# First products of a hybrid encoder block on x with channels in rows, the norm's roots applied behind them

## The chip, the cores and the metric

One core of a Trainium2 chip. The metric is the device time of one execution in microseconds, from the core's own records; the profile is of one such execution. TensorE multiplies, VectorE (DVE), ScalarE (ACT) and GpSimd (POOL) work on tiles in SBUF (GpSimd reads and writes SBUF alone, the others PSUM too), and SP issues most DMAs. All engines run their own queues in order and wait for each other by semaphores.

## What is computed

A block on x of 512 tokens by 1024 channels, float32, cut here to its first part:

```python
h = rmsnorm(x, norm1_g)                 # x * rsqrt(mean(x*x) + eps) * g
proj = h @ w_in                         # 1024 x 3488
q_a, kv_a, k_rope = proj[:, :256], proj[:, 256:384], proj[:, 384:416]
lru_x, lru_y, gate_logits = proj[:, 416:928], proj[:, 928:1440], proj[:, 1440:]
```

lru_x goes through a convolution of 4 taps along the tokens, two gates (products of 128 by 128 blocks) and a scan in both directions; q_a, kv_a and k_rope go through norms and into 8 heads of attention; both results are gated, merged, projected, added to x, and a SwiGLU network and a last norm follow.

## The kernel before

Every product of two float32 matrices is made of three products: each operand is split into a high half (a ScalarE copy to a shorter format) and a low half (VectorE: the operand less its high half), and `product` (lines 471 to 475) adds high by low, low by high and high by high in PSUM. Weights come by DMA into two slots `raw[0]` and `raw[1]`, two tiles a slot, and `split_hi` (ScalarE, L297) and `split_lo` (VectorE, L310) write them into four slots of `w_hi` and `w_lo`. `w_ready` counts tiles that are split, `w_used` tiles that TensorE is done with; a split waits until its slot's former tile is used, and SP issues the load of a pair (`load`, L480) when the pair that held the slot is split. All queues are written out by hand in one order of tiles: T_X (4 tiles of lru_x columns), T_A (4 tiles of the 416 columns of q_a, kv_a and k_rope, each with two of the eight channel tiles), T_G0 (gate weights of the LRU, forward), T_Y (4 tiles of lru_y), T_V, T_G1, the tiles of the heads, and so on.

The opening. SP loads x by tiles of tokens (2 x 0.5 MB), the first 1 MB of lru_x weights, the other half of x, the other 1 MB (L491 to L501), then eight small rows of parameters (L504 to L513). For each half of the tokens ScalarE squares and sums x, VectorE and ScalarE make the root with one step of refinement (`refine`, L1075), VectorE scales x by it (L1125), TensorE turns it in 16 transposes (`transpose_half`, L1614), ScalarE writes the high half of hT with the gain (`norm_hi`, L704) and VectorE the low half (`norm_lo`, L1099). Four column tiles of lru_x are then made of products 256 tokens wide, half by half of the tokens (`norm_and_tiles`, L1637, `half_tile`, L1625). 30 transposes of a unit matrix go ahead of everything (L1652).

Behind it: ScalarE copies each lru_x tile out of PSUM (L738), VectorE runs the four taps on it (L1143 to L1151) and splits one A tile after each (L1152); TensorE does the A tiles (L1658 to L1670) into banks 4 to 7, the gates (`lru_gates`, L1672), whose second part needs banks that VectorE has emptied by copying pa (L1165), and T_Y tiles (L1696), after the second of which it turns the normed pa (L1700 to L1705). On VectorE the copies of pa are followed by the decay rates (18 small steps, L1170 to L1182), the norms of pa and the low halves of T_Y+2, T_Y+3 and T_V (L1206). On ScalarE the copies are followed by sigmoids and squares of pa, a root (L764), sigmoids again (L765) and the same three high halves (L766).

## Time and profile before

| | us |
|---|---|
| median of 3 runs | 678.21 (677.44 to 678.53) |
| the profiled execution | 677.54 |
| its span, first to last instruction | 675.7 |
| TensorE busy | 662.6 (98%) |
| VectorE, ScalarE, GpSimd busy | 531.1, 403.0, 73.0 |

Times in the profile count from the first instruction. A busy matmul is not one at its peak, since matmuls overlap: what one costs is read from the starts of those that follow it. A line of a timeline gives start, length, engine, line of the code, output<-inputs, shape and count, and in brackets how long the engine had been idle before and for whom it waited. PE is TensorE's multiplications, PEld its loading of weights, SPq and ACTq the issuing of DMAs.

### The profile page before, as it was taken

What the parts mean: (1) busy time and instruction counts of PE and PEld (TensorE: products, weight loads), DVE (VectorE), ACT (ScalarE), POOL (GpSimd) and SP (SyncE); (2) the same over time, 40 slices, a digit from 0 to 9 for tenths busy, and PEclk for the clock granted to TensorE, in tenths of its full rate; (3) what the DMA queues carried; (4) which work ended last, traced back from release to release, by engine and by line L of the source; (5) the groups of instructions that cost most, each with busy time, mean ns of one, the idle gap of its engine ahead of it and who ended that gap; (6) DMA issues with size and microseconds to landing.
All of it is one profiled execution on the core that took longest, in us unless ns stands there. A gap on an engine that the chain in (4) does not pass through costs nothing.

```text
span 675.7 us, 10962 instructions
## 1 busy us (share of the span) xinstructions
PE 662.6 (98%) x4006; PEld 592.5 (88%) x4006; DVE 531.1 (79%) x846; ACT 403.0 (60%) x677; POOL 73.0 (11%) x72
## 2 busy tenths in 40 slices
PE   7999999999999999999999999999999999999995
PEld 6998888888888878888899999999999998888884
DVE  5686648788888886873679997888777769899896
ACT  6537678788777874232565644455554455556574
POOL 0000401110222200000000000000000003314240
PEclk9999999999999999999999999999999999999999
DMA  7333202222222326334062444422444317999903
GB/s 252 121 102 102 73 11 68 68 72 68 63 71 69 120 68 236 107 125 125 10 174 67 127 125 126 120 70 64 120 124 125 124 47 173 240 273 174 169 1 124
DMA packets 83314, 75.94 MB, mean 112 GB/s; under 512 B 6415, under 2 KB 67022, under 8 KB 83278
## 3 DMA queue, kind: packets, MB, share of 16 engines
q1 hardware_dynamic: 77246, 63.93, 31.6%
q0 software_dynamic: 6016, 11.54, 9.7%
q8 instruction: 21, 0.34, 0.2%
q14 instruction: 15, 0.12, 0.1%
q10 hardware_dynamic: 16, 0.00, 0.0%
HBM read 73.37 MB, written 2.10 MB: 112 GB/s over the span
## 4 chain that ended last, share of the span: by engine, by line
PE 90%; DVE 4%; DMA 3%; ACT 1%; issue 1%; SPq 0%; DVEq 0%
PE ps L473 15%; PE ps L475 15%; PE ps L474 15%; PE ps L1883 10%; PE ps L1886 10%; PE ps L1885 10%; PE ps L1956 4%; PE ps L1960 4%; PE ps L1958 4%; DMA scr<-in_w_ffn_down_dram 2%; PE ps L1792 2%; PE ps L1742 1%; DMA raw<-in_w_in_dram 1%; PE ps L1739 1%; DVE w_lo L1379 1%; PE ps L1621 1%
## 5 line engine op out<-in xcount | busy, mean ns | idle before, releaser
L473 PE MATMUL ps<-hT_hi,w_lo 128*128 128x512 f32 (+1 forms) x288 | 100.3, 348 | 1.9 <-DVE hT_lo L1106 1.4
L475 PE MATMUL ps<-hT_hi,w_hi 128*128 128x512 f32 (+1 forms) x288 | 98.6, 342 | 0.0
L474 PE MATMUL ps<-hT_lo,w_hi 128*128 128x512 f32 (+1 forms) x288 | 98.6, 342 | 0.0
L317 DVE TENSOR_TENSOR w_lo<-raw,w_hi 128x1024 fp32r<-128x1024 f32 (+3 forms) x55 | 64.3, 1173 | 34.0 <-ACT w_hi L307 32.7
L1883 PE MATMUL ps<-f_hi,w_lo 128*128 128x256 f32 x320 | 90.7, 283 | 0.0
L1885 PE MATMUL ps<-f_lo,w_hi 128*128 128x256 f32 x320 | 90.6, 283 | 0.0
L1886 PE MATMUL ps<-f_hi,w_hi 128*128 128x256 f32 x320 | 90.6, 283 | 0.0
L307 ACT ACTIVATE w_hi<-raw 128x1024 fp32r<-128x1024 f32 (+3 forms) x55 | 53.7, 985 | 38.7 <-PE ps L475 36.5
L942 ACT ACTIVATE w_hi<-scr 128x1024 fp32r<-128x1024 f32 x50 | 51.9, 1056 | 37.3 <-PE ps L1886 32.9
L1886 PE MATMUL ps<-hT_hi,w_hi 128*128 128x256 f32 x240 | 68.0, 283 | 0.0
L1883 PE MATMUL ps<-hT_hi,w_lo 128*128 128x256 f32 x240 | 68.0, 283 | 0.0
L1885 PE MATMUL ps<-hT_lo,w_hi 128*128 128x256 f32 x240 | 68.0, 283 | 0.0
L1415 DVE TENSOR_TENSOR w_lo<-scr,w_hi 128x1024 fp32r<-128x1024 f32 x50 | 59.5, 1221 | 6.0 <-ACT w_hi L942 5.7
L473 PEld LDWEIGHTS ps<-hT_hi,w_lo 128*128 128x128 f32 x288 | 54.5, 189 | 9.4 <-DVE w_lo L317 2.4
L1883 PEld LDWEIGHTS ps<-f_hi,w_lo 128*128 128x128 f32 x320 | 61.5, 192 | 0.1
L1886 PEld LDWEIGHTS ps<-f_hi,w_hi 128*128 128x128 f32 x320 | 61.5, 192 | 0.0
L1885 PEld LDWEIGHTS ps<-f_lo,w_hi 128*128 128x128 f32 x320 | 61.5, 192 | 0.0
L1956 PE MATMUL ps<-w_hi,f_lo 128*128 128x512 f32 x154 | 60.2, 391 | 0.3 <-DVE f_lo L1374 0.2
L475 PEld LDWEIGHTS ps<-hT_hi,w_hi 128*128 128x128 f32 x288 | 54.5, 189 | 6.3
L1960 PE MATMUL ps<-w_hi,f_hi 128*128 128x512 f32 x154 | 60.0, 389 | 0.0
L1958 PE MATMUL ps<-w_lo,f_hi 128*128 128x512 f32 x154 | 60.0, 389 | 0.0
L474 PEld LDWEIGHTS ps<-hT_lo,w_hi 128*128 128x128 f32 x288 | 54.6, 190 | 6.0
(215 smaller groups left out, 1561.0 us busy)
## 6 DMA issues: line engine op xcount, KB each, us to landing
raw<-in_w_in_dram SPq DMA_DIRECT2D x12, 1024.0 KB
raw<-in_w_ffn_gate_dram SPq DMA_DIRECT2D x12, 512.0 KB, 4.8
raw<-in_w_ffn_up_dram SPq DMA_DIRECT2D x12, 512.0 KB, 5.1
raw<-in_w_ffn_down_dram POOLq DMA_DIRECT2D x12, 512.0 KB, 9.8
scr<-in_w_ffn_down_dram SPq DMA_DIRECT2D x11, 512.0 KB, 8.0
scr<-in_w_ffn_gate_dram SPq DMA_DIRECT2D x10, 512.0 KB, 5.2
scr<-in_w_ffn_up_dram SPq DMA_DIRECT2D x10, 512.0 KB, 6.0
raw<-in_w_out_dram SPq DMA_DIRECT2D x4, 1024.0 KB
```

The costliest lines, as they stand in the source:

```text
L307: last = nc.scalar.activation(split_view(w_hi, kind, t0 % 4), raw_view(kind, t0 // 2 % 2, t0 % 2), ACT.Copy)
L317: last = nc.vector.tensor_tensor(split_view(w_lo, kind, t0 % 4), raw_view(kind, t0 // 2 % 2, t0 % 2), split_view(w_hi, kind, t0 % 4).bitca ...
L473: nc.tensor.matmul(dst, l_lo, r_hi, start=start, stop=False)
L474: nc.tensor.matmul(dst, l_hi, r_lo, start=False, stop=False)
L475: return nc.tensor.matmul(dst, l_hi, r_hi, start=False, stop=stop)
L1415: nc.vector.tensor_tensor(st_split(w_lo, tile), st_source(par, tile), st_split(w_hi, tile).bitcast(F32), ALU.subtract).then_inc(w_ready, 1)
L1883: nc.tensor.matmul(dst, wl[:, k, :], x_hi[:, k, :], start=start and k == 0, stop=False, skip_group_check=True)
L1885: nc.tensor.matmul(dst, wh[:, k, :], x_lo[:, k, :], start=False, stop=False, skip_group_check=True)
L1886: last = nc.tensor.matmul(dst, wh[:, k, :], x_hi[:, k, :], start=False, stop=k == 3, skip_group_check=True)
L1956: nc.tensor.matmul(dst, f_lo[:, n % 8, tok], w_hi[:, n % 4, col], start=first, stop=False, skip_group_check=True)
L1958: nc.tensor.matmul(dst, f_hi[:, n % 8, tok], w_lo[:, n % 4, col], start=False, stop=False, skip_group_check=True)
L1960: last = nc.tensor.matmul(dst, f_hi[:, n % 8, tok], w_hi[:, n % 4, col], start=False, stop=end, skip_group_check=True)
```

## The change

x is handed over a second time, transposed (channels in rows: `x_t`), so that a tile of channels needs no transposes. SP loads it channel tile by channel tile, in turns with the matching rows of the lru_x weights. The first products run on x times the gain, without the roots: four channel tiles for all four column tiles, then column tile by column tile the other four. ScalarE squares x, GpSimd adds the eight squares, TensorE turns the sums so that VectorE can reduce them to a sum for each token, the roots are refined and turned into a row over tokens (`root_row`), and VectorE multiplies lru_x by the row as it moves it out of PSUM. The A tiles too run on x without roots, which come in with the copies of pa. GpSimd multiplies x by the row (`x_rooted`), and hT is written once more, high half and low half, for T_Y and all that follow. Products are 512 tokens wide. The diff, cut to its core (the old opening is in the code above):

```diff
+        root_row = store[:, 21, :]
+        def x_rooted(k):
+            return scr[:, k if k < 4 else 4 + k, :]
...
+            def load_x(n, k0, count):
+                sync.dma_start(x_ch[:, k0:k0 + count, :], x_t_v[:, k0:k0 + count, :]).then_inc(x_in[n], 16)
+            def load_wx(k0, count, done, inc=16):
+                dst = raw[:, k0 // 4, 512 * (k0 % 4):512 * (k0 % 4) + 512 * count].rearrange("p (k n) -> p k n", k=count)
+                sync.dma_start(dst, w_in_v[:, k0:k0 + count, C_LX:C_LX + W]).then_inc(done, inc)
+            load_x(0, 0, 1)
+            load_wx(0, 1, wx_in[0])
+            load_x(1, 1, 1)
+            load_wx(1, 1, wx_in[1])
+            load_x(2, 2, 2)
+            load_wx(2, 2, raw_in[0], PAIR_INC)
+            load_x(3, 4, 2)
+            load_wx(4, 2, wx_in[2])
+            load_x(4, 6, 2)
+            load_wx(6, 2, raw_in[1], PAIR_INC)
             def row_load(r, src):
                 sync.dma_start(rows[r:r + src.shape[0], :], src).then_inc(prm_in, 16)
...
+            for k in range(1, KD):
+                pool.wait_ge(sq_ready, k + 1)
+                if k > 1:
+                    pool.wait_ge(sq_sum, k - 1)
+                nc.gpsimd.tensor_tensor(squares[:, 0, :], squares[:, 0, :], squares[:, k, :], ALU.add).then_inc(sq_sum, 1)
+            pool.wait_ge(row_ready, 1)
+            for k in range(KD):
+                nc.gpsimd.tensor_tensor(x_rooted(k), x_ch[:, k, :], root_row, ALU.mult).then_inc(rooted, 1)
...
+            def x_hi(k):
+                act.wait_ge(x_in[k if k < 2 else 1 + k // 2], 16)
+                nc.scalar.activation(hT_hi[:, k, :], x_ch[:, k, :], ACT.Copy,
+                                     scale=prm[:, ROW_G1 + k:ROW_G1 + k + 1]).then_inc(h_half, 1)
+            def square(k):
+                nc.scalar.activation(squares[:, k, :], x_ch[:, k, :], ACT.Square, scale=float(D) ** -0.5).then_inc(sq_ready, 1)
+            for k in range(2):
+                x_hi(k)
+                act.wait_ge(wx_in[k], 16)
+                nc.scalar.activation(w_hi[:, 0, 512 * k:512 * k + 512], raw[:, 0, 512 * k:512 * k + 512],
+                                     ACT.Copy).then_inc(w_half if k else wx_half, 1)
+            square(0)
+            square(1)
+            for g in range(1, 4):
+                x_hi(2 * g)
+                if g == 2:
+                    act.wait_ge(wx_in[2], 16)
+                else:
+                    act.wait_ge(raw_in[g // 2], PAIR_INC)
+                nc.scalar.activation(w_hi[:, g, :], raw[:, g // 2, 1024 * (g % 2):1024 * (g % 2) + 1024],
+                                     ACT.Copy).then_inc(w_half, 1)
+                x_hi(2 * g + 1)
+                square(2 * g)
+                square(2 * g + 1)
+            act.wait_ge(rms_ready, 2)
+            nc.scalar.activation(rstd[:, 0, 0:NT], rms[:, 0, 0:NT], ACT.Sqrt).then_inc(rstd_ready, 2)
+            split_hi(act, T_A)
+            act.wait_ge(row_turned, 1)
+            nc.scalar.activation(root_row, ps[:, 6, :], ACT.Copy).then_inc(row_ready, 1)
+            split_hi(act, T_A + 1)
             act.wait_ge(lam_neg, 1)
             nc.scalar.activation(sp[:, 1, :], sp[:, 0, :], ACT.Exp).then_inc(lam_exp, 1)
-            act.wait_ge(s_pad, 1)
-            for n in range(NB):
-                tile_used(act, T_X + n)
-                nc.scalar.activation(xp[:, n, LEFT:LEFT + SEQ], ps[:, n, :], ACT.Copy).then_inc(xp_ready, 1)
-                split_hi(act, T_A + n)
+            def h_hi(k):
+                act.wait_ge(rooted, k + 1)
+                tile_used(act, T_A + k // 2)
+                nc.scalar.activation(hT_hi[:, k, :], x_rooted(k), ACT.Copy,
+                                     scale=prm[:, ROW_G1 + k:ROW_G1 + k + 1]).then_inc(h_half, 1)
             for n in range(NB):
                 act.wait_ge(xc_full, n + 1)
                 nc.scalar.activation(f_hi[:, FXC + n, :], xc[:, n, :], ACT.Copy).then_inc(xc_half, 1)
-                if n == 0:
+                if n < 2:
+                    split_hi(act, T_A + 2 + n)
+                if n == 2:
                     split_hi(act, T_G0)
-                if n in (2, 3):
-                    split_hi(act, T_Y + n - 2)
+                    h_hi(0)
+                    h_hi(1)
+                if n == 3:
+                    h_hi(2)
+                    h_hi(3)
+                    split_hi(act, T_Y)
+            h_hi(4)
+            h_hi(5)
+            split_hi(act, T_Y + 1)
+            h_hi(6)
+            h_hi(7)
...
+            def x_lo(k):
+                dve.wait_ge(h_half, k + 1)
+                nc.vector.scalar_tensor_tensor(hT_lo[:, k, :], x_ch[:, k, :], prm[:, ROW_G1 + k:ROW_G1 + k + 1],
+                                               hT_hi[:, k, :].bitcast(F32), ALU.mult, ALU.subtract).then_inc(h_ready, 1)
+            for k in range(2):
+                if k:
+                    dve.wait_ge(w_half, 1)
+                else:
+                    dve.wait_ge(wx_half, 1)
+                nc.vector.tensor_tensor(w_lo[:, 0, 512 * k:512 * k + 512], raw[:, 0, 512 * k:512 * k + 512],
+                                        w_hi[:, 0, 512 * k:512 * k + 512].bitcast(F32), ALU.subtract).then_inc(
+                                            w_ready if k else wx_ready, 1)
+                x_lo(k)
+            for g in range(1, 4):
+                split_lo(dve, T_X + g)
+                x_lo(2 * g)
+                x_lo(2 * g + 1)
+            dve.wait_ge(ss_turned, 1)
+            link(nc.vector.reduce_sum(ssq[:, 0, 0:NT], ps[:, 5, :].rearrange("p (t n) -> p t n", t=NT), AX_X))
+            link(nc.vector.tensor_scalar(mse[:, 0, 0:NT], ssq[:, 0, 0:NT], EPS, None, ALU.add))
+            nc.vector.reciprocal(rms[:, 0, 0:NT], mse[:, 0, 0:NT]).then_inc(rms_ready, 2)
+            refine(0, 0, NT, 2, done=root_ready)
+            nc.vector.sem_inc(ssq_ready, 4)
+            dve.wait_ge(row_ready, 1)
+            dve.wait_ge(s_pad, 1)
+                if n < NB - 1:
+                    dve.wait_ge(lx_done, n + 1)
+                else:
+                    tile_used(dve, T_X + n)
+                nc.vector.tensor_tensor(xp[:, n, LEFT:LEFT + SEQ], ps[:, n, :], root_row, ALU.mult).then_inc(xp_ready, 1)
...
                                         ALU.subtract).then_inc(xc_ready, 1)
-                if n == 0:
+                if n == 2:
                     split_lo(dve, T_G0)
-                if n in (2, 3):
-                    split_lo(dve, T_Y + n - 2)
+                if n == 3:
+                    split_lo(dve, T_Y)
             for t in range(NT):
+                if t == 2:
+                    split_lo(dve, T_Y + 1)
                 a_done_wait(dve, t)
-                nc.vector.tensor_copy(pa[:, t, 0:CA], ps[:, 4 + t, 0:CA]).then_inc(pa_ready, 1)
+                nc.vector.tensor_scalar(pa[:, t, 0:CA], ps[:, 4 + t, 0:CA], rstd[:, 0, t:t + 1], None,
+                                        ALU.mult).then_inc(pa_ready, 1)
+            for k in range(KD):
+                dve.wait_ge(h_half, KD + k + 1)
+                nc.vector.scalar_tensor_tensor(hT_lo[:, k, :], x_rooted(k), prm[:, ROW_G1 + k:ROW_G1 + k + 1],
+                                               hT_hi[:, k, :].bitcast(F32), ALU.mult, ALU.subtract).then_inc(h_ready, 1)
...
         @block.tensor
         def _(pe):
-            def cols_tile(t0, dt, bank, ks=range(KD)):
+            def cols_tile(t0, dt, bank, ks=range(KD), with_roots=False):
                 wh = split_view(w_hi, "cols", t0 % 4)
                 wl = split_view(w_lo, "cols", t0 % 4)
                 if 0 in ks:
                     pe.wait_ge(w_ready, dt + t0 + 1)
                 for k in ks:
+                    if with_roots:
+                        pe.wait_ge(h_ready, KD + k + 1)
                     last = product(ps[:, bank, :], wh[:, k, :], wl[:, k, :], hT_hi[:, k, :], hT_lo[:, k, :],
                                    k == 0, k == KD - 1)
                 return last
...
-            for n in range(30):
+            for n in range(12):
...
+            def lx_matmul(k, n, x_part, w_part, start, stop):
+                return nc.tensor.matmul(ps[:, n, :], w_part[:, k // 2, 512 * (k % 2) + P * n:512 * (k % 2) + P * n + P],
+                                        x_part[:, k, :], start=start, stop=stop, skip_group_check=True)
+            for k in range(4):
+                if k < 1:
+                    pe.wait_ge(wx_half, 1)
+                else:
+                    pe.wait_ge(w_half, k // 2 + 1)
+                pe.wait_ge(h_half, k + 1)
+                for n in range(NB):
+                    lx_matmul(k, n, hT_hi, w_hi, not k, False)
+                if k < 1:
+                    pe.wait_ge(wx_ready, 1)
+                else:
+                    pe.wait_ge(w_ready, k // 2 + 1)
+                for n in range(NB):
+                    lx_matmul(k, n, hT_hi, w_lo, False, False)
+                pe.wait_ge(h_ready, k + 1)
+                for n in range(NB):
+                    last = lx_matmul(k, n, hT_lo, w_hi, False, False)
+                if k % 2:
+                    used(last)
+            pe.wait_ge(prm_in, 16 * 8)
+            nc.tensor.transpose(ps[:, 7, 0:N_ROWS], rows[0:N_ROWS, :], ident[0:N_ROWS, 0:N_ROWS]).then_inc(prm_t, 1)
+            for n in range(NB):
+                for k in range(4, KD):
+                    if not n:
+                        pe.wait_ge(w_ready, k // 2 + 1)
+                        pe.wait_ge(h_ready, k + 1)
+                    lx_matmul(k, n, hT_hi, w_lo, False, False)
+                    lx_matmul(k, n, hT_lo, w_hi, False, False)
+                    last = lx_matmul(k, n, hT_hi, w_hi, False, k == KD - 1)
+                if n < NB - 1:
+                    last.then_inc(lx_done, 1)
+                else:
+                    used(last, 2)
+                if n == 0:
+                    pe.wait_ge(sq_sum, KD - 1)
+                    for t in range(NT):
+                        ins = nc.tensor.transpose(ps[:, 5, P * t:P * t + P], squares[:, 0, P * t:P * t + P], ident[:, :])
+                    ins.then_inc(ss_turned, 1)
+                if n == 1:
+                    pe.wait_ge(root_ready, 1)
+                    for t in range(NT):
+                        ins = nc.tensor.transpose(ps[:, 6, P * t:P * t + P],
+                                                  rstd[:, 0, t:t + 1].to_broadcast([P, P]), ident[:, :])
+                    ins.then_inc(row_turned, 1)
+            pe.wait_ge(row_ready, 1)
...
+                if m == 0:
+                    used(cols_tile(T_Y + m, 0, m, with_roots=True))
+                else:
+                    used(cols_tile(T_Y + m, 0, m))
...
```

## Rows read from the trace of the kernel before

**Rows 1.** The page, chain that ended last: its shares by engine.

```profile
PE 90%; DVE 4%; DMA 3%; ACT 1%; issue 1%; SPq 0%; DVEq 0%
```

**Rows 2.** The chain in order of time, opening: start, us, what.

```profile
1.67 7.29 DMA raw<-in_w_in_dram
8.97 1.07 ACT w_hi L307
10.07 1.23 DVE w_lo L317
11.29 3.14 DVE hT_lo L1106 x8
```

**Rows 3.** Timeline of TensorE: the first instruction of each stage.

```profile
11.83 0.36 PE L473 MATMUL ps<-hT_hi,w_lo 128*128 128x256 f32 x1 [1.25 <-DVE hT_lo L1106]
...
37.99 0.35 PE L473 MATMUL ps<-w_hi,hT_lo 128*128 128x416 f32 x1
...
56.11 0.40 PE L473 MATMUL ps<-f_hi,w_lo 128*128 128x512 f32 x1
...
62.05 0.39 PE L473 MATMUL ps<-hT_hi,w_lo 128*128 128x512 f32 x1
...
72.94 1.91 PE L1704 MATMUL ps<-ident,store 128*128 128x128 f32 x16
74.60 0.48 PE L473 MATMUL ps<-hT_hi,w_lo 128*128 128x512 f32 x1
```

**Rows 4.** Windows: stretch, length, engines' busy time (instructions), granted clock, DMA share, GB/s.

```profile
2.00:13.60 11.60, 9.29 (x61) 8.88 (x62) 6.86 (x20) 7.56 (x17) 0.00 (x0) 1.00 1.02 361
46.70:50.30 3.60, 3.60 (x21) 3.59 (x21) 1.91 (x3) 0.00 (x0) 0.00 (x0) 1.00 1.00 294
...
60.00:75.00 15.00, 15.00 (x76) 12.65 (x75) 12.48 (x46) 12.82 (x31) 5.81 (x4) 1.00 0.18 49
```

**Rows 5.** Timeline of ScalarE.

```profile
43.78 1.14 ACT L742 ACTIVATE f_hi<-store 128x512 fp32r<-128x512 f32 x2
...
57.38 1.28 ACT L755 ACT_TABLE_LOAD   x1
58.68 2.42 ACT L755 ACTIVATE xt<-ps,prm 128x512 f32<-128x512 f32 x4
```

**Rows 6.** Timelines of GpSimd and VectorE where both work on large tiles.

```profile
69.19 7.46 POOL L617 TENSOR_TENSOR xt<-xt,store 128x512 f32<-128x512 f32 x4 [67.62 <-ACT xt L755]
70.09 5.41 DVE L317 TENSOR_TENSOR w_lo<-raw,w_hi 128x1024 fp32r<-128x1024 f32 x3 [1.76 <-ACT w_hi L307]
...
112.16 1.29 POOL L623 TENSOR_TENSOR store<-store,scr 128x512 f32<-128x512 f32 x1 [14.99 <-ACT scr L840]
112.54 1.29 DVE L1281 TENSOR_TENSOR f_lo<-ps,f_hi 128x512 fp32r<-128x512 f32 x2 [1.20 <-ACT f_hi L836]
...
195.62 1.29 POOL L648 TENSOR_TENSOR xt<-xt,scr  x1 [6.14 <-DVE xt L1299]
196.67 0.27 DVE L1259 TENSOR_SCALAR nbias<-mx 128x2 f32<-128x2 f32 x1
```

**Rows 7.** Timeline of VectorE: taps, and the first and last of the decay rates.

```profile
30.55 0.55 DVE L1143 TENSOR_SCALAR store<-store,prm 128x512 f32<-128x512 f32 x1 [0.77 <-ACT store L738]
31.13 2.33 DVE L1146 SCALAR_TENSOR_TENSOR store<-store,prm 128x512 f32<-128x512 f32 x3
...
34.31 0.55 DVE L1143 TENSOR_SCALAR store<-store,prm 128x512 f32<-128x512 f32 x1
...
60.53 0.17 DVE L1171 TENSOR_SCALAR sp<-sp 128x8 f32<-128x8 f32 x1
...
63.88 0.37 DVE L1069 TENSOR_SCALAR mse<-ssq 128x4 f32<-128x4 f32 x2
```

**Rows 8.** Timeline of SP: it issues the T_Y loads.

```profile
45.70 2.13 SPq L483 DMA_DIRECT2D raw<-in_w_in_dram  x2
```

**Rows 9.** Line 1653, warm-up: weight loads, ns min/median/max, first and last start in us.

```profile
L1653 PEld LDWEIGHTS ps<-ident x30: 140/230/231, 2.8 to 7.8; 128*128 128x128 f32 x30
```

More of the change, by code:

```diff
@@ L181, in build @@
         gate_21 = scr[:, 17, 0:256]
-        x_in = [sem(f"x_in{t}") for t in range(NT)]
+        x_in = [sem(f"x_in{n}") for n in range(5)]
+        wx_in = [sem(f"wx_in{n}") for n in range(3)]
+        wx_half, wx_ready = sem("wx_half"), sem("wx_ready")
+        sq_ready, sq_sum, ss_turned, root_ready, row_turned, row_ready, rooted, lx_done = (
+            sem("sq_ready"), sem("sq_sum"), sem("ss_turned"), sem("root_ready"), sem("row_turned"), sem("row_ready"),
+            sem("rooted"), sem("lx_done"))
         x_back = sem("x_back")
@@ L274, in kind_of @@
         def kind_of(t):
-            if t < T_A or T_Y <= t < T_V:
+            if t < T_A:
+                return "plain"
+            if T_Y <= t < T_V:
                 return "cols"
@@ L1635, in half_tile @@
                 return last
-            def norm_and_tiles(src, count, base, t0, bank, h_sem):
-                for j in range(4):
-                    half_tile(t0 + j, bank + j, 0, h_sem if not j else None)
-                    if j == 1:
-                        transpose_half(src, count, 1, base)
-                for j in range(4):
-                    used(half_tile(t0 + j, bank + j, 1, h_sem if not j else None))
-                    if j == 0:
-                        pe.wait_ge(prm_in, 16 * 8)
-                        nc.tensor.transpose(ps[:, 7, 0:N_ROWS], rows[0:N_ROWS, :],
-                                            ident[0:N_ROWS, 0:N_ROWS]).then_inc(prm_t, 1)
@@ L1995 @@
     tab_q, tab_k = rope_constants()
[L1996 removed]
+    for name, a in [(n, inputs[n]) for n in _INS] + [("rope_q", tab_q), ("rope_k", tab_k),
+                                                         ("x_t", np.asarray(inputs["x"])[0].T)]:
         a = np.ascontiguousarray(a)
```

65 lines of the change are left out of this document (9 added, 56 removed).

## The prediction, made before the changed kernel was run

> **What bounds the kernel now.** I read the chain that ended last first: TensorE holds 90% of it [rows 1], so the kernel gets shorter only where TensorE starts earlier or stops waiting. The chain in order of time shows the one long wait: the first 1 MB of weights lands at 8.97 us, ScalarE and VectorE split it, VectorE makes eight low halves of h, and the first product starts at 11.83 [rows 2, 3]. Until then the DMA engines are full: 361 GB/s at a share of 1.02 over 2.0 to 13.6 us [rows 4]. The TensorE timeline then gives the marks that I steer by [rows 3]: lru_x products from 11.83, the 96 products of the A tiles from 37.99 to 56.11 (4.53 us a tile), lru gates from 56.11, the first T_Y tile at 62.05, transposes of pa at 72.94, tile T_Y+2 at 74.60. From 60 to 75 us TensorE is busy 15.00 of 15.00 us [rows 4], so **whatever the change gains or loses is read at the start of T_Y+2**, and passes to the end.
>
> **The change part by part.** Times are on the clock of the profiled execution (677.54 us; 0.67 under the median of 678.21).
>
> *Arrivals.* The same 4.2 MB come in, in another order. In before 2.1 MB had been ordered when the weights landed at 8.97 [rows 2]; now 2.1 MB are ordered with channels 0 to 3 complete, so I put these at 9.0, and the other 2.1 MB at 361 GB/s [rows 4], 5.8 us, at 14.8. Channels 0 and 1 come about 3.5 to 6 us (0.26 MB apiece), so products start near 5, 7 us earlier than now. The A loads are issued at the second split pair, near 11, and land by 17 behind the rest; nobody asks for them before 26. Removed: 18 of the 30 warm-up transposes (the remaining 12 reach to about 5.5), 32 transposes of x, two rms chains, four scalings; 16 transposes take 1.75 to 1.9 us [rows 3]. Products 512 wide cost 0.227 us (48 from 62.05 to 72.94 [rows 3]), so 96 take 21.8. Were TensorE alone the limit, the A tiles would begin some 8 us early. It isn't.
>
> *Who feeds the products.* ScalarE from 9.0 on: five x halves, three splits and six squares, at 0.55 (second of two 512-wide copies, 1.14 less 0.6 [rows 5]) and 1.0: last square 18.1; this is not the end. The sum of squares is seven GpSimd additions of 128x512, both inputs in SBUF; VectorE meanwhile makes the low halves, also from two SBUF inputs. What such a pair does to each other is in [rows 6]: from 69.19 four GpSimd multiplications and three VectorE subtractions (two 1024 wide, one 512) ran **one after another in turn**, 7.46 us in all, a subtraction taking 1.8 us on average where it takes 1.23 alone [rows 2]. Four of 1.15, two of 1.08 and one of 0.55 make this. With a VectorE input in PSUM there is no wait: at 112.54 two subtractions took their 1.29 beside a GpSimd one. So from 10.05 (first 1024-wide split) three splits (1.08), six x_lo (0.55) and six additions (1.15) take turns: 3.2+3.3+6.9 = 13.4, last x_lo at 23.5. TensorE, which waits for it in the first column block, has that block at 24.3, turns the sums (4 transposes, 0.44) by 24.7, does the second block (12 products, 2.75) by 27.5; VectorE and ScalarE need for reduction, root and refinement 0.7 and eight small steps of 0.2 (17 such take 3.35 [rows 7]), 27.0, hidden under the block. Transposes of the roots, 0.6, and the 0.6 copy of the row: root_row stands at R = 28.7. Bounds: 24.6 if nobody took turns (last square 18.1, two additions, then the same 4.4 us), 30.5 if the loads come 1.5 to 2 us later. I take 28.7, since [rows 6] shows this very kind of pair.
>
> *Convolution.* VectorE now also moves lru_x out of PSUM (in before ScalarE did): 0.65 more in each turn of four, whose period was 3.76 (30.55 to 34.31 [rows 7]): 4.4 a turn, 17.5 for four. Behind VectorE's new wait for root_row stand all taps and the splits of the A tiles, and TensorE waits for these. With it start eight GpSimd multiplications (x times root_row), which wait for the same root_row. Three taps and the split read two SBUF inputs. The first tap is a TENSOR_SCALAR; [rows 6] has a small one at 196.67 that took 0.27 and ended, like the GpSimd operation of 195.62, at 196.9, where such an operation takes 0.17 [rows 7], so I let it wait too. Taking turns at 1.15 for each GpSimd operation, the four turns end at R+9.1, +15.9, +20.3 and +24.7; GpSimd is done at +13.6. Lower bound 17.5, upper 26.7 (all eight operations in the way, 1.15 each). I take 24.7: it is what alternation gives. Let X be the end of the last A split: X = 28.7+24.7 = 53.4. In before it was 45.7, when SP issued the load that waits for it [rows 8]. If the first tap did not wait, X would be 1.0 earlier. The Trainium skill, page "SBUF — State Buffer", section "Who interferes with whom", counts tensor_scalar in its two-port mode among the operations that block GpSimd; by it X is 53.4, without it 52.4, and no row shows the 512-wide form beside GpSimd.
>
> *From X to T_Y+2.* Here the order of the queues decides. The SP queue issues the T_Y weights when the last A split is made, as now [rows 8]; 1 MB begins to flow 1.0 us later and takes 3.6 [rows 4], landed X+5.0. Then, in a row: high half of T_Y (1.05), h_hi twice (1.15), high half of T_Y+1 (1.05), its low half (1.2; VectorE has it ahead of the third copy of pa), two copies of pa (1.1), eight low halves of the rooted h (0.6 each, 5.0), the decay chain behind them (3.35 [rows 7]), mean and inverse (0.6), root (0.3), table load (1.28), four sigmoids (2.4 [rows 5]), high half of T_Y+2 (1.05) and low half (1.4 beside GpSimd): 26.0. New in this chain are the eight low halves, and T_Y+1's low half ahead of the last two copies of pa. In before X to T_Y+2 was 74.6 - 45.7 = 28.9, filled by TensorE's own work. TensorE's own way is shorter: A tiles to X+4.5, gates with their waits for pa to X+11.4, two T_Y tiles to X+22.4, transposes 24.2. So it stands 1.8 us ahead of T_Y+2, for the weights. Uncertain by -1.5 to +1.
>
> *Sum.* T_Y+2 starts at 53.4+26.0 = 79.4 in place of 74.60: +4.8 us, 682.3 on the profiled clock, 683.0 by the median. Costed at nothing: the rooting on GpSimd itself (done at R+13.6, ScalarE takes its first result near R+20); the row of parameters, whose eight small loads now stand behind ten larger ones in SP's queue and which TensorE wants after four channel tiles, near 16.6 (the last eight products behind the low half of tile 3, 14.5; if it were 3 us late, x_lo of tile 5, at 20, would still be later); ScalarE's root at once for four columns; the exponent's table load, 1.28, on a ScalarE that then waits for taps; the gate weights (issued at the second A split, R+15.9, used past R+20). Behind T_Y+2 nothing is late: value products come 11 us after it.
>
> **Rivals.**
> (1) *Faster: the turns are not taken in the convolution.* VectorE's taps wait for their own predecessor each time, and GpSimd might slip into these gaps at no cost. Then X = 28.7+17.5 = 46.2, T_Y+2 at 72.2: -2.4, 675.8. With none in the opening either, R = 24.6, X = 42.1, T_Y+2 at 68.1: -6.5, 671.7. For it: the gaps exist; against: [rows 6], and a GpSimd operation (1.3) is longer than any gap. It decides at X = 48.6, that is when the eight operations cost VectorE less than 2.4 us.
> (2) *No change.* The eight operations cost 1 to 4 us, or the tail is 24.5 and R 27: 677 to 679.5. For it: two of the eight lie beside the move out of PSUM.
> (3) *Slower still: TensorE's clock.* Before the first A tile TensorE has nothing to do from 33.5 (fourth block) to 37.8, and it has gaps of 1 to 2 us earlier. The warm-up shows two speeds: weight loads of 230 ns, then 140 [rows 9], while the granted clock reads 1.00 in both [rows 4]. If it goes back, one slow A tile (up to 4.5 us) is covered by the 1.8 us of lead and the waits for pa; a second adds 3.7: 686.7. The Trainium skill, "TensorE: Matmul & The Clock Gate", part 1, says that an idle TensorE falls back to the lower of two clocks, 1.2 of 2.4 GHz; by that alone nothing up to that price is added, and no row here shows a fall back.
>
> **How the numbers follow.** Forecast, R 27.5 to 30.5 and turns taken: 0.58, 680.5 to 685.5. No change: 0.13. Faster: 0.22 (0.15 for 675.8, 0.07 for 671.7). Slower still: 0.07. 0.2% is 1.36 us, about what a measurement of this kernel can tell from no change. Faster 0.22, same 0.13, slower 0.65. Both signs are held, but most is on one side; the forecast's own range is 680.5 to 685.5. The range for 8 in 10 goes down to 675.0, to take in the first faster case with its 0.8 us for arrivals, and up to 686.0; left out are the 671.7 case, most of the clock case and tails, 0.17.
>
> **What would show it.** Right: the GpSimd additions of squares and x times root_row alternating with VectorE's, each longer than 1.3 and the taps above 0.78 while they run; root_row near 28.7; last A split near 53; TensorE idle for some 4 us ahead of the first A tile and for 1 to 2 us ahead of T_Y+2. Wrong: taps of 0.75 beside running multiplications (rival 1), T_Y+2 earlier than 74.6, or slow weight loads in the A tiles (rival 3).

## The result, and the profile after

| | before | after |
|---|---|---|
| median of 4 runs each | 677.99 us | 686.15 us (685.43 to 687.13) |
| ratio, 95% interval | | 1.0121 (1.0104 to 1.0139) |
| profiled execution, its span | 677.54, 675.7 us | 686.61, 684.8 us |
| root_row read first by VectorE (R) | | 32.12 |
| last A split done (X), read at VectorE's next instruction | 45.59 | 56.21 |
| first product of T_Y+2 | 74.60 | 83.15 |

The change costs 1.2%. The forecast was 683.0, 675.0 to 686.0: the side and the mechanism came out, the size lay 3.15 us too low, just beyond the range. From T_Y+2 to the end of the span it is 601.1 us before and 601.65 after, so the loss stands almost whole at that mark (+8.55). SP issues the T_Y loads 0.11 us behind X in both (45.70 in [rows 8], 56.32).

The page's chain that ended last, by engine; [rows 1] gave TensorE 90%:

```profile
PE 76%; DVE 10%; issue 6%; DMA 4%; ACT 2%; POOL 1%; SPq 0%; DVEq 0%; POOLq 0%; ACTq 0%
```

TensorE's timeline of after (start, length, operation, in brackets the idle time before it), answering to [rows 3]:

```profile
5.50 2.06 PE L1728 MATMUL ps<-hT_hi,w_hi 128*128 128x512 f32 x4
...
19.47 0.47 PE L1728 MATMUL ps<-hT_hi,w_lo 128*128 128x512 f32 x1 [1.40 <-DVE hT_lo L1179]
...
21.16 0.47 PE L1728 MATMUL ps<-hT_hi,w_lo 128*128 128x512 f32 x1 [0.75 <-DVE hT_lo L1179]
...
21.69 0.53 PE L1728 MATMUL ps<-hT_hi,w_hi 128*128 128x512 f32 x1
24.04 0.77 PE L1728 MATMUL ps<-hT_hi,w_lo 128*128 128x512 f32 x1 [1.82 <-DVE hT_lo L1179]
...
26.74 1.05 PE L1768 MATMUL ps<-ident,scr 128*128 128x128 f32 x4
...
40.95 0.43 PE L490 MATMUL ps<-w_hi,hT_lo 128*128 128x416 f32 x1 [4.01 <-DVE w_lo L334]
...
80.47 1.97 PE L1827 MATMUL ps<-ident,store 128*128 128x128 f32 x16 [0.93 <-DVE store L1286]
83.15 0.47 PE L490 MATMUL ps<-hT_hi,w_lo 128*128 128x512 f32 x1 [0.71 <-DVE w_lo L334]
```

Products start 6.3 us earlier than before (5.50 for 11.83), and the first A tile 3 us later (40.95 for 37.99). In between TensorE waits for VectorE each time. Windows of after (length, busy time of PE, weight loads, DVE, ACT, POOL, granted clock, DMA share, GB/s) show something else in the same stretch:

```profile
20.00:22.00 2.00, 1.25 (x5) 0.48 (x3) 2.00 (x2) 0.00 (x0) 1.86 (x2) 0.95 0.00 0
22.00:28.00 6.00, 4.18 (x12) 3.23 (x12) 3.02 (x6) 0.00 (x0) 0.15 (x1) 0.50 0.59 192
28.00:30.00 2.00, 2.00 (x9) 1.62 (x8) 1.42 (x7) 0.89 (x2) 0.00 (x0) 0.85 0.07 24
...
42.00:46.00 4.00, 4.00 (x15) 3.86 (x14) 3.90 (x4) 0.00 (x0) 3.06 (x2) 0.57 0.00 0
```

The granted clock is 0.50, the lower of the two levels (1.2 GHz), from 22 to 28 us, and the mean of 0.57 shows it again in the first A tile; in [rows 4] it never left 1.00. Its mean of 0.95 from 20 to 22 means 0.2 us at the lower level, so it fell near 21.8, within the product of 21.69, ahead of the gap of 1.82 and behind those of 1.40 and 0.75. Now the two engines that share large tiles, as [rows 6] showed them: GpSimd's additions and multiplications, then VectorE in the first turn of the convolution, the first tap of the second, the taps of the third and the instruction that marks X:

```profile
15.08 7.07 POOL L652 TENSOR_TENSOR scr<-scr 128x512 f32<-128x512 f32 x4 [0.21 <-ACT scr L754]
32.17 12.89 POOL L655 TENSOR_TENSOR scr<-xt,store 128x512 f32<-128x512 f32 x8 [10.02 <-ACT store L781]
```

```profile
32.12 0.69 DVE L1216 TENSOR_TENSOR store<-ps,store 128x512 f32<-128x512 f32 x1 [2.01 <-ACT store L781]
32.85 0.89 DVE L1219 TENSOR_SCALAR store<-store,prm 128x512 f32<-128x512 f32 x1
33.78 5.02 DVE L1222 SCALAR_TENSOR_TENSOR store<-store,prm 128x512 f32<-128x512 f32 x3
38.72 2.08 DVE L334 TENSOR_TENSOR w_lo<-raw,w_hi 128x832 fp32r<-128x832 f32 x1
...
41.45 0.79 DVE L1219 TENSOR_SCALAR store<-store,prm 128x512 f32<-128x512 f32 x1
...
47.96 0.55 DVE L1219 TENSOR_SCALAR store<-store,prm 128x512 f32<-128x512 f32 x1
48.55 2.33 DVE L1222 SCALAR_TENSOR_TENSOR store<-store,prm 128x512 f32<-128x512 f32 x3
...
56.21 1.89 DVE L1231 TENSOR_TENSOR f_lo<-store,f_hi 128x512 fp32r<-128x512 f32 x3
```

Three taps take 5.02 us while GpSimd multiplies and 2.33 when it is done (45.06), as in [rows 7]; the split 2.08 instead of 1.02. The move out of PSUM keeps its 0.69. GpSimd pays too: 1.6 to 1.8 us an operation, where 1.29 is its time alone [rows 6]. In the opening the groups of VectorE (count, busy time, mean ns) show the same:

```profile
L1179 DVE SCALAR_TENSOR_TENSOR hT_lo<-xt,prm,hT_hi 128x512 fp32r<-128x512 f32 x7 | 9.2, 1344 | 0.0
L334 DVE TENSOR_TENSOR w_lo<-raw,w_hi 128x1024 fp32r<-128x1024 f32 x3 | 5.8, 1946 | 1.8 <-ACT w_hi L770 1.8
```

### The profile page after: what moved, and what is told of

Its sections match the earlier page's. It is cut to its first block, busy times and chain, and to the rows that moved or that the text cites. A ratio compares the mean times of both kernels' runs of the same rounds, so it can differ in the third digit from the quotient of the medians.

```text
span 684.8 us, 10714 instructions
## 1 busy us (share of the span) xinstructions
PE 662.6 (97%) x3868; PEld 585.0 (85%) x3868; DVE 547.1 (80%) x839; ACT 405.9 (59%) x674; POOL 96.8 (14%) x87
## 4 chain that ended last, share of the span: by engine, by line
PE 76%; DVE 10%; issue 6%; DMA 4%; ACT 2%; POOL 1%; SPq 0%; DVEq 0%; POOLq 0%; ACTq 0%
PE ps L490 12%; PE ps L492 12%; PE ps L491 12%; PE ps L2006 8%; PE ps L2009 8%; PE ps L2008 8%; PE ps L2079 4%; PE ps L2083 4%; PE ps L2081 4%; DVE w_lo L334 2%; DMA scr<-in_w_ffn_down_dram 2%; DVE store L1222 2%; PE ps L1915 2%; DMA raw<-in_w_in_dram 2%; DVE hT_lo L1179 1%
## 5 line engine op out<-in xcount | busy, mean ns | idle before, releaser
L334 DVE TENSOR_TENSOR w_lo<-raw,w_hi 128x1024 fp32r<-128x1024 f32 (+3 forms) x54 | 66.4, 1232 | 29.1 <-ACT w_hi L324 26.1
L490 PE MATMUL ps<-hT_hi,w_lo 128*128 128x512 f32 (+1 forms) x224 | 81.6, 364 | 0.9 <-DVE w_lo L334 0.7
L492 PE MATMUL ps<-hT_hi,w_hi 128*128 128x512 f32 (+1 forms) x224 | 80.5, 359 | 0.0
L491 PE MATMUL ps<-hT_lo,w_hi 128*128 128x512 f32 (+1 forms) x224 | 80.4, 359 | 0.0
L324 ACT ACTIVATE w_hi<-raw 128x1024 fp32r<-128x1024 f32 (+3 forms) x51 | 49.5, 977 | 28.6 <-PE ps L492 23.9
L696 POOL DMA_DIRECT2D raw<-in_w_ffn_down_dram x12 | 14.6, 1215 | 345.1 <-DVE w_lo L1461 345.1
L490 PEld LDWEIGHTS ps<-hT_hi,w_lo 128*128 128x128 f32 x224 | 42.3, 189 | 8.2 <-issue 1.5
L492 PEld LDWEIGHTS ps<-hT_hi,w_hi 128*128 128x128 f32 x224 | 42.3, 189 | 6.3
```

The source lines that it names most:

```text
L334: last = nc.vector.tensor_tensor(split_view(w_lo, kind, t0 % 4), raw_view(kind, t0 // 2 % 2, t0 % 2), split_view(w_hi, kind, t0 % 4).bitca ...
L490: nc.tensor.matmul(dst, l_lo, r_hi, start=start, stop=False)
L491: nc.tensor.matmul(dst, l_hi, r_lo, start=False, stop=False)
L492: return nc.tensor.matmul(dst, l_hi, r_hi, start=False, stop=stop)
```

## The experiments

All changed kernels start from the kernel after, but for the last. Each was timed in five rounds (5 to 12 executions) beside the kernel before, whose median was 678.18 (e1 to e4), 677.76 (e5 to e9), 677.68 (e10, e11) and 677.93 (e12, e13). These four groups ran on four chips, and their medians of the kernel before differ by up to 0.5 us, so differences across groups are no finer than that. Marks in us, from the profiled execution of each, while medians are those of all executions:

| run | R | X | X-R | T_Y+2 | T_Y+2 - X | median | ratio to before, 95% |
|---|---|---|---|---|---|---|---|
| after | 32.12 | 56.21 | 24.1 | 83.15 | 26.9 | 686.15 | 1.0121 (1.0104 to 1.0139) |
| e1_no_root_mult | 32.25 | 50.19 | 17.9 | 77.04 | 26.9 | 679.87 | 1.0020 (1.0010 to 1.0031) |
| e2_no_square_add | 24.97 | 49.06 | 24.1 | 76.16 | 27.1 | 679.50 | 1.0017 (1.0008 to 1.0026) |
| e3_pe_busy | 29.86 | 53.94 | 24.1 | 82.17 | 28.2 | 685.28 | 1.0105 (1.0087 to 1.0122) |
| e4_decay_early | 31.88 | 55.97 | 24.1 | 80.93 | 25.0 | 684.19 | 1.0086 (1.0073 to 1.0099) |
| e5_root_held | 32.46 | 50.39 | 17.9 | 80.75 | 30.4 | 683.51 | 1.0081 (1.0066 to 1.0096) |
| e7_no_gpsimd | 25.52 | 43.45 | 17.9 | 70.16 | 26.7 | 672.93 | 0.9925 (0.9912 to 0.9939) |
| e8_adds_on_dve | 27.24 | 51.31 | 24.1 | 78.11 | 26.8 | 681.06 | 1.0044 (1.0031 to 1.0058) |
| e9_adds_held_decay | 26.06 | 43.99 | 17.9 | 78.17 | 34.2 | 681.36 | 1.0055 (1.0042 to 1.0069) |
| e10_all_on_dve | 27.26 | 45.20 | 17.9 | 74.42 | 29.2 | 678.46 | 1.0005 (0.9995 to 1.0015) |
| e11_busy_decay_late | 31.42 | 55.50 | 24.1 | 80.20 | 24.7 | 681.92 | 1.0057 (1.0043 to 1.0071) |
| e12_sig_first | 27.11 | 45.05 | 17.9 | 72.10 | 27.1 | 674.50 | 0.9944 (0.9931 to 0.9958) |

**Without the eight multiplications** (e1). h reads the squares instead.

```diff
-            pool.wait_ge(row_ready, 1)
-            for k in range(KD):
-                nc.gpsimd.tensor_tensor(x_rooted(k), x_ch[:, k, :], root_row, ALU.mult).then_inc(rooted, 1)
...
```

> GpSimd's eight multiplications of x by the root row are left out; h is then made of the squares, so the roots are missing from what follows (work left out: eight multiplications of 128x512). Theory (GpSimd and VectorE take turns in the convolution): the taps fall to 0.75 us each, the first tap to 0.55, the convolution from root_row to the end of the last A split goes from 24.1 to about 17.5 us, T_Y+2 starts some 6.6 us earlier (near 76.5), and the time is about 679.6 us. Rival A (the turns are covered, the tail waits for something else, the weight load or TensorE): T_Y+2 stays near 83 and the time within 1 us of 686.1. Rival B (what rules is the late root row, not the convolution): the convolution shortens but less than 2 us of it reaches the end.

VectorE's convolution in this run, by groups:

```profile
L1218 DVE SCALAR_TENSOR_TENSOR store<-store,prm 128x512 f32<-128x512 f32 x12 | 9.0, 752 | 0.4
L334 DVE TENSOR_TENSOR w_lo<-raw,w_hi 128x832 fp32r<-128x832 f32 x4 | 4.1, 1020 | 0.0
```

Theory, in size: taps 0.75, X-R 17.9, and 6.28 us off the median. All of the turns in the convolution reach the end.

**Without the seven additions** (e2): GpSimd's loop of additions is out.

```diff
...
-                    pe.wait_ge(sq_sum, KD - 1)
+                    pe.wait_ge(sq_ready, KD)
```

> GpSimd's seven additions of squares are left out; the root row is made of the first tile of channels alone (work left out: seven additions of 128x512). Theory (the additions slow VectorE's splits by turns, and these hold back the first block and the root): the hT_lo splits take 0.75 us instead of 1.7 to 1.8 and w_lo 1.22 instead of 2.3, the last hT_lo ends near 19 instead of 24.5, root_row ends near 24.8 instead of 32.1, the convolution keeps its 24 us, and the time is about 679 us (7 less). Part of these 7 is the fallen TensorE clock: by the theory the gaps of PE between 18 and 24 shrink and the clock is granted at 1.00 throughout. Rival A (the first block waits for the transfers and ScalarE's work, which end at 18.7 either way): root_row not before 29, time above 683. Rival B (the clock falls all the same): products 0.43 us apart somewhere between 18 and 27, time near 681.

VectorE's groups in the opening, and the windows:

```profile
L1174 DVE SCALAR_TENSOR_TENSOR hT_lo<-xt,prm,hT_hi 128x512 fp32r<-128x512 f32 x7 | 5.0, 746 | 0.0
L334 DVE TENSOR_TENSOR w_lo<-raw,w_hi 128x1024 fp32r<-128x1024 f32 x3 | 3.7, 1225 | 3.0 <-ACT w_hi L765 3.0
```

```profile
20.00:24.00 4.00, 4.00 (x22) 3.27 (x21) 1.70 (x7) 0.99 (x2) 0.00 (x0) 1.00 0.77 287
24.00:30.00 6.00, 5.77 (x27) 4.47 (x25) 4.92 (x4) 2.88 (x4) 4.98 (x4) 1.00 0.00 0
```

R comes 7.15 us earlier, and 6.65 of this is in the median. Without GpSimd's part VectorE even waits for ScalarE (3.0 us ahead of the splits, 1.8 in the kernel after); its last hT_lo ends at 19.55 instead of 24.56, which is 5.0 of the 7.15, and the other 2.15 lie behind it, where the clock now stays at 1.00. That the late splits brought the fall about fits this profile; e3 and e11 show that it does not follow from the gaps every time.

**TensorE kept busy in the gaps** (e3).

```diff
+                        for _ in range((6, 3, 9, 0)[k - 4]):
+                            nc.tensor.transpose(ps[:, 6, 0:P], ident[:, :], ident[:, :])
                         pe.wait_ge(w_ready, k // 2 + 1)
                         pe.wait_ge(h_ready, k + 1)
```

> Eighteen transposes of the identity into a bank that is not used yet stand ahead of the waits for channel tiles 4, 5 and 6 (6, 3 and 9 of them), so that TensorE is busy where it idled 1.40, 0.75 and 1.82 us; nothing is left out. Theory (the clock fell because of the gaps, and cost the step to the root row 1.5 to 2.5 us): granted clock 1.00 from 20 to 30, products 0.23 us apart from 24, first block ends near 25.3 instead of 26.74, root_row near 30 instead of 32.1, time 684 to 684.7. Rival A (the fallen clock is covered by other waits): clock up, root_row earlier by under 0.5, time 686. Rival B (the fall comes from something other than TensorE's gaps): clock still 0.50 between 22 and 28, time 686 or a little more.

Windows of this run, to be held against those of the kernel after:

```profile
20.00:22.00 2.00, 1.92 (x12) 1.52 (x12) 2.00 (x1) 0.00 (x0) 1.86 (x2) 1.00 0.00 0
22.00:28.00 6.00, 4.07 (x20) 3.37 (x21) 4.15 (x11) 0.68 (x2) 1.23 (x1) 1.00 0.62 199
```

In the profiled execution the clock stayed up and R fell by 2.26, of which 0.1 is an earlier last hT_lo (24.45 for 24.56): the fallen clock is some 2.15 us of R, the same as in e2. The transposes did not fill the last gap: TensorE still idled 1.97 us ahead of the product of 23.93. The median fell by 0.87 only, and six runs spread from 683.76 to 687.18. In the profile ScalarE began to split T_Y 6.75 us after the load's issue, 1.3 later than in the kernel after. So this run shows the price in R, not at the end.

**Gaps and decay chain** (e11): the same transposes, and the chain moved down.

```diff
                 nc.vector.tensor_copy(val[:, t, :], ps[:, 4 + t, :]).then_inc(v_ready, 1)
+            dve.wait_ge(lam_exp, 1)
...
```

> Nothing is left out; the eighteen transposes that keep TensorE busy in the first block's gaps, and the decay chain behind the copies of the value projections. It is to settle how much of the fallen clock reaches the end: in the first run with the transposes the root row came 2.3 us earlier in the profile, but the median fell by 0.9 only, with the load of T_Y landing 1.3 us later after its issue. Theory (the 2.3 reach the end, that landing was chance): 2.3 and the 2.0 of the moved chain, about 681.9, root_row near 29.8, T_Y's split on ScalarE 5.3 to 5.6 us after the last A split. Rival (the load or TensorE takes it back each time): 683.3 or more, with T_Y's split on ScalarE over 6.3 us behind the last A split.

The median, 681.92, is the theory's, but the profiled execution (683.49) is not its witness: there the clock fell in spite of the transposes, and R was 31.42. TensorE's timeline and the windows:

```profile
20.82 1.14 PE L1758 MATMUL ps<-ident 128*128 128x128 f32 x9
23.94 0.68 PE L1729 MATMUL ps<-hT_hi,w_lo 128*128 128x512 f32 x1 [1.98 <-DVE hT_lo L1179]
```

```profile
22.00:26.00 4.00, 2.06 (x5) 1.72 (x6) 2.75 (x5) 0.00 (x0) 1.25 (x1) 0.75 0.66 200
26.00:28.00 2.00, 2.00 (x9) 1.62 (x9) 0.37 (x1) 0.00 (x0) 0.00 (x0) 0.64 0.55 198
```

The nine transposes lasted 1.14 us and left a gap of 1.98, and the clock fell near its end. But e3 had the same transposes and a gap of 1.97, TensorE's starts up to there agree within 0.3 us, and its clock stayed at 1.00; so these gaps alone do not decide, and what does stays open. The other four executions, 681.58 to 682.08, had a mean granted clock of 0.995 to 0.996, this one 0.993. That the clock there falls in some executions of one kernel and not in others fits both runs and their spread; it was seen in two profiles, not shown for the rest.

**Decay chain in VectorE's wait** (e4): its 18 small operations moved up.

```diff
                 if n == 3:
+                    dve.wait_ge(lam_exp, 1)
...
                     split_lo(dve, T_Y)
```

> VectorE's chain for the decay (18 small operations, 3.3 us at 72.70 to 75.98) is moved ahead of the split of tile T_Y, where VectorE waited 3.05 us (59.8 to 62.88); nothing is left out. Theory (from the end of the last A split on, VectorE's stream sets the start of T_Y+2, so what stands in it ahead of the roots of the next norm counts in full): split of T_Y ends near 64.1 to 64.4 instead of 64.0, T_Y+2 starts 2.8 to 3.2 us earlier, time near 683.1. Rival A (the tail is TensorE's own, or ScalarE's sigmoids and table loads): T_Y+2 moves by under 1 us, time 685.2 to 686.2.

2.0 us of 3.3 come back in the median. The transposes before T_Y+2 start at 79.26 with no idle time on TensorE ahead of them: behind VectorE's stream TensorE itself stood next, as the prediction's lead of 1.8 us said.

**Multiplications held back** (e5); ScalarE's first two splits of h stand one step later as well.

```diff
             pool.wait_ge(row_ready, 1)
+            pool.wait_ge(xc_full, NB)
...
```

> Nothing is left out; GpSimd's eight multiplications of x by the root row wait until the convolution's last block is done (and ScalarE's first two splits of h stand behind the split of the last convolved block). Theory (the turns of the two engines are what the convolution costs more): taps 0.75 us throughout, convolution 17.5 instead of 24.1, the multiplications then run beside VectorE's next 12 us, of which some 3 were idle, and make these 0.5 to 2 us longer, because h_lo needs the last of them: 680 to 681.5 us. Rival A (the turns are only moved): the multiplications cost behind the convolution what they cost in it, because the next products wait for h: 684.5 to 686. Rival B: no loss at all behind the convolution, as where they were left out: 679.9.

GpSimd, then VectorE behind X in this run:

```profile
49.68 15.40 POOL L656 TENSOR_TENSOR scr<-xt,store 128x512 f32<-128x512 f32 x8 [26.68 <-DVE store L1223]
```

```profile
50.39 5.18 DVE L1232 TENSOR_TENSOR f_lo<-store,f_hi 128x512 fp32r<-128x512 f32 x3
55.49 2.28 DVE L334 TENSOR_TENSOR w_lo<-raw,w_hi 128x1024 fp32r<-128x1024 f32 x1
```

X is 5.8 us earlier, T_Y+2 only 2.4, the median 2.6: between theory and rival A. More than half of the turns moved: three subtractions took 5.18 for 1.89 in the kernel after, and TensorE idled 2.34 us, up to the end of the split behind them.

**Neither part of GpSimd** (e7): the diffs of e1 and e2 together.

> Both of GpSimd's parts are left out: the additions of squares and the multiplications by the root row (work left out: seven additions and eight multiplications of 128x512; the root comes from the first tile of channels and h is made of squares). Theory (two delays in series on one chain, each by the turns of GpSimd and VectorE): the two gains, 6.3 and 6.65 against 686.15, add up to 13, T_Y+2 starts near 70, time near 673.2. Rival (another engine is next: TensorE's own products, or the transfers, stand just behind the chain): the second gain is partly lost, 675 to 678; TensorE would then show no idle time ahead of the transposes before T_Y+2.

13.2 us less, for 6.28 + 6.65 = 12.9 apart: two costs in series on one chain. Without them the reordering itself is worth 0.75% (0.9925) against the kernel before, with work left out.

**Additions on VectorE** (e8).

```diff
+            def square_add(k):
+                dve.wait_ge(sq_ready, k + 1)
...
+                nc.vector.tensor_tensor(squares[:, 0, :], squares[:, 0, :], squares[:, k, :], ALU.add).then_inc(sq_sum, 1)
...
```

> Nothing is left out; the seven additions of squares go from GpSimd to VectorE, between its splits. Theory (beside GpSimd's additions the splits take twice their time, and a gap of VectorE ahead of 10.7 and 0.67 us ahead of two weight splits is free): 7 additions of 0.69 us cost VectorE 4.8 us, of which about 2 lie in idle time, the last hT_lo ends near 21, the last addition near 22.4, root_row ends near 27 instead of 32.1, time near 681. Rival A (the additions cost as much on VectorE as beside it): root_row near 31 or later, 685 to 686. Rival B (the clock falls in the gaps that VectorE's later splits leave): root_row 28 to 29, granted clock under 1.00 between 20 and 28, 682 to 683.

R 27.24 and 681.06, as the theory said: seven additions on a busy VectorE cost less than seven on an idle GpSimd beside it. Of the 4.9 us of R, 3.3 are the last hT_lo (21.28 for 24.56). Most of the rest is the clock, which in this profile stayed at 1.00 from 14 to 30 us, so the gain is not that of the turns alone.

**Three edits together** (e9): the diffs of e8, e5 and e4.

> Nothing is left out; three edits together: the additions of squares on VectorE, the multiplications by the root row held back until the convolution is done, the decay chain ahead of the split of T_Y. Theory (three separate costs of one chain): the gains add up, some 5, 5 and 2 us off 686.15, about 674, which would be below the kernel before at 678.2. Rival A (the held multiplications and the moved decay chain compete for the same idle time of VectorE): 676 to 677. Rival B (behind the shortened chain TensorE or the transfers rule, as in the kernel before): 677.5 to 678.5.

A miss by 7 us. X is 12.2 us earlier than in the kernel after, and 7.2 of these are lost again. VectorE's first instructions behind X and the decay chain, now both beside GpSimd's late multiplications (43.29 to 56.68), and the windows behind them:

```profile
43.99 5.18 DVE L1236 TENSOR_TENSOR f_lo<-store,f_hi 128x512 fp32r<-128x512 f32 x3
...
52.98 1.24 DVE L1243 TENSOR_SCALAR sp<-sp 128x8 f32<-128x8 f32 x1
54.26 0.20 DVE L1244 RECIPROCAL sp<-sp 128x8 f32<-128x8 f32 x1
54.49 0.98 DVE L1245 TENSOR_TENSOR sp<-sp 128x8 f32<-128x8 f32 x1
55.51 1.20 DVE L1246 TENSOR_TENSOR sp<-sp 128x8 f32<-128x8 f32 x1
```

```profile
57.00:61.00 4.00, 0.00 (x0) 0.00 (x0) 3.66 (x16) 3.97 (x6) 0.00 (x0) 0.61 0.00 0
61.00:66.00 5.00, 4.99 (x14) 3.99 (x15) 5.00 (x8) 4.28 (x18) 0.00 (x0) 0.63 0.41 119
```

The larger part is that of e5: four subtractions and a split take 9.1 us (43.99 to 53.06) where they took 3.6 in the kernel after. Then three operations of eight columns, 0.17 us alone, take some 1 us each beside GpSimd, while the reciprocal between them takes 0.20 as in the kernel after, and the chain needs 6.2 us for 3.3. The split of T_Y and the copies of pa behind them come late, TensorE idles 5.14 us ahead of 61.02, and then runs 5 us at 0.63.

**Everything on VectorE** (e10): the diff of e8, the chain as in e11, and the multiplications in VectorE's stream; ScalarE's splits of h stand later to match (one ahead of the split of T_Y, two ahead of that of T_Y+1, five behind it).

```diff
+            def root_mult(k):
+                nc.vector.tensor_tensor(x_rooted(k), x_ch[:, k, :], root_row, ALU.mult).then_inc(rooted, 1)
...
+                    for k in range(4):
+                        root_mult(k)
                     split_lo(dve, T_Y)
...
```

> Nothing is left out. VectorE does the additions of squares (as in the run that moved them alone) and also the eight multiplications by the root row, four of them in its wait ahead of the split of T_Y, two ahead of the split of T_Y+1, two ahead of h_lo; GpSimd does none. The decay chain goes behind the copies of the value projections, where VectorE waits about 5 us. Theory (what was lost is lost to turns of the two engines, so that the same work in VectorE's own stream costs its plain 0.69 us and fills idle time): last A split near 44, the multiplications add 5.5 us of which 2.8 lie in idle time, T_Y+2 near 72 to 73, time 674.5 to 676.5, below the kernel before. Rival A (VectorE's stream grows as much as the turns had cost): 679 to 681. Rival B (TensorE's clock falls in the gap that the later h leaves ahead of T_Y, as in the run with the three edits): granted clock under 1.00 between 50 and 70, 677 to 680.

T_Y+2 stands where it stood before (74.42 for 74.60), and the time is that of before, in the range of rival B; but the clock was at 1.00 from 50 to 70 us in the profile. The missing 2 us, in the timelines of ScalarE and TensorE:

```profile
58.33 1.33 ACT L782 ACTIVATE hT_hi<-scr,prm 128x512 fp32r<-128x512 f32 x2 [2.12 <-DVE scr L1228]
59.69 1.28 ACT L808 ACT_TABLE_LOAD   x1
...
61.72 0.50 PE L490 MATMUL ps<-hT_hi,w_lo 128*128 128x512 f32 x1 [2.86 <-ACT xt L808]
```

None of the three causes: VectorE has time, but the sigmoids that free TensorE's banks are queued on ScalarE behind two splits of h that wait for VectorE.

**Sigmoids first** (e12: e10 with h_hi of tiles 6 and 7 behind the first sigmoids).

```diff
             gate_sigmoids(0, 0)
+            h_hi(6)
+            h_hi(7)
...
```

> Nothing is left out. As the run with everything on VectorE, but ScalarE's first four sigmoids and their table load stand ahead of the last two splits of h (h_hi of channel tiles 6 and 7), which wait for VectorE's last two multiplications. In that run TensorE stood 2.86 us ahead of T_Y, because the sigmoids that free its banks were queued on ScalarE behind these two splits, and from there on had no idle time up to T_Y+2. Theory (this order is what took back the gain): T_Y starts near 59 instead of 61.7, T_Y+2 near 71.5 to 72 instead of 74.4, time 675 to 676, below the kernel before. Rival (the last h_lo, which now come later, hold T_Y back inside): T_Y+2 within 1 us of 74.4, time 677.5 to 678.5.

TensorE's first product of T_Y and of T_Y+2:

```profile
59.45 0.47 PE L490 MATMUL ps<-hT_hi,w_lo 128*128 128x512 f32 x1 [0.88 <-DVE hT_lo L1255]
...
72.10 0.48 PE L490 MATMUL ps<-hT_hi,w_lo 128*128 128x512 f32 x1
```

674.50 us, 0.56% below the kernel before and 1.7% below the kernel after, with nothing left out. Against e10 it is 2.3 us at T_Y+2 and in the span (673.2 for 675.5), and 4.0 by the medians; the 1.7 between these was not traced, but e10's other executions spread up to 680.11 at a lower mean clock (0.989 to 0.997, here 0.998 in all).

**Control on the kernel before** (e13): the move of e11's chain alone.

> The kernel before, with the decay chain alone moved behind the copies of the value projections; nothing is left out. A control: is that part of a gain open to the kernel before as well? Theory (there TensorE has no idle time ahead of the transposes at 72.94, so VectorE's 3.3 us in front of them are covered): 677.2 to 678.2, no difference. Rival (VectorE's stream holds the start of T_Y+2 there too): 675 to 676.

677.94 against 677.93, ratio 0.9997 (0.9987 to 1.0007): covered there. The moved chain alone explains nothing of what e12 gains on the kernel before.

## Why the prediction was wrong in size and right in kind

**Direction and cause: right.** The two engines take turns wherever VectorE reads two tiles of SBUF; the four turns ended at R+8.6, +15.1, +19.6 and +24.1 where alternation had given 9.1, 15.9, 20.3 and 24.7, and GpSimd was done at R+12.9 (forecast 13.6). Rival 1 (no turns) falls with the taps of 1.67, and e1 prices them: 6.3 us. The Trainium skill, page "SBUF — State Buffer", section "Who interferes with whom", says the same of a VectorE operation with two SBUF inputs beside a GpSimd one that reads SBUF; these traces agree (taps of 1.67 us beside GpSimd, 0.75 without it in e1).

**The convolution: 24.1 for 24.7.** The turns were priced 1.0 too high (24.1 less the 17.9 of e1 makes 6.2, for 7.2), and the plain convolution 0.4 too low (17.9 for 17.5); the two in part cancel by luck. The step that let the first tap wait in full was too dear: it took 0.89 and 0.79 beside GpSimd and 0.55 alone, so some 0.6 in two turns, not the 1.0 put down for it. The three taps of the first turn lost 2.7, not three times 1.15.

**The failed step: R, 28.7 forecast, 32.1 measured.** This term alone is 3.4 us short. 1.05 of it is the last x_lo, 24.56 for 23.5: the first 1024-wide split began at 10.68, not 10.05, because the weights that ScalarE splits ahead of it came near 9.6, not 9.0; from there three splits, six x_lo and six additions took 13.9 for 13.4. ScalarE, then VectorE:

```profile
9.59 1.06 ACT L770 ACTIVATE w_hi<-raw 128x1024 fp32r<-128x1024 f32 x1 [0.47 <-DMA raw<-in_w_in_dram]
...
10.68 1.23 DVE L334 TENSOR_TENSOR w_lo<-raw,w_hi 128x1024 fp32r<-128x1024 f32 x1 [1.84 <-ACT w_hi L770]
...
23.16 1.40 DVE L1179 SCALAR_TENSOR_TENSOR hT_lo<-xt,prm,hT_hi 128x512 fp32r<-128x512 f32 x2
```

Some 2.15 are TensorE's clock (e3): the end of the first block, the turning of the sums and the start of the second block ran at 0.50, products 0.43 us apart where 0.227 had been used. The prediction had seen the gaps ("it has gaps of 1 to 2 us earlier") but let the clock fall only ahead of the A tiles, as a rival of 0.07 with a price beyond its lead. There it fell as well (0.57 in 42 to 46, four us of idle time before it), and cost nothing, if only just: the first A tile ended at 47.27, and the second waits for its split at 47.24 anyway and starts at 47.38. In the first block, where VectorE waits for TensorE's sums, nothing covered it. The Trainium skill, page "TensorE: Matmul & The Clock Gate", part 1, has the two levels that the rows show; what these rows add is that TensorE had stood still for only 1.40 and 0.75 us, with products between, from 18.1 us to the fall near 21.8.

**The tail: 26.9 for 26.0.** The T_Y weights were split 5.6 us behind X, not 5.0 (SP and ScalarE of after, answering to [rows 8]); eight h_lo took 5.3 for 5.0; from the last low half to the product 1.6 for 1.4.

```profile
56.32 3.33 SPq L500 DMA_DIRECT2D raw<-in_w_in_dram  x2
...
61.79 1.06 ACT L324 ACTIVATE w_hi<-raw 128x1024 fp32r<-128x1024 f32 x1 [4.54 <-DMA raw<-in_w_in_dram]
```

e4 fits the order that the step named: VectorE's stream first, TensorE close behind.

Together 3.4 - 0.6 + 0.95 = 3.75 at T_Y+2, 83.15 for 79.4; another 0.55 come behind that mark, where the forecast had put nothing. The median is then 3.15 above the forecast, since the profiled execution lies 0.46 above its median, where that of the kernel before lay 0.67 below. With the 2.15 of the clock in it the sum would have given 685.15 by the median, 1.0 below the measured. The prediction's lower bound for R does not add up: 18.1, two additions of 1.29 [rows 6] and 4.4 make 25.1, not 24.6 (e2, without additions, has 24.97).

**What was costed at nothing** held for the parameter row (turned at 17.80, ahead of a wait for VectorE) and the exponent's table load (done at 34.2, ScalarE's next wait ends at 38.8). The rooting on GpSimd was done long before it was wanted, and its price lay elsewhere, in the taps.

## What to carry to other kernels

Before work is given to an idle GpSimd, look at what VectorE reads meanwhile: if GpSimd reads SBUF and VectorE reads two tiles of it, they take turns. Here seven additions cost less in VectorE's own stream (e8) than beside it, and holding the multiplications back moves more than half of their turns to the next stage (e5, e9). When a chain has been shortened, ask what is queued ahead of the next release on each engine; here a swap of two splits and four sigmoids was worth 2.3 us at the next stage (e10 to e12). And where TensorE is fed piecemeal, read the granted clock of that very stretch before the durations of a warm one are used for it.
